# A decoder layer on eight cores: order of the first loads, of V's copies, of P V and scores, and the weights of the last down-projection

## The diff under test

In the opening, GpSimd loads only the first Q and K weights at once; V's weights and the second group of x wait until the first group of x has landed. For later groups, S comes ahead of Q, and the copies of V out of PSUM come behind the next group's whole norm. Within an attention item, P V of two items earlier is put directly ahead of the scores, and both portions of filler follow. The last transposes of attention go between matmuls of the output projection. In the last third of down, half of the weights are loaded into OB's free columns while gate and up still run, the rest when gate and up are done, and both groups use them; the last group is split into two spans of 256 columns with norms of their own.

```diff
+SPANS = [(t, 0, GT) for _ in range(2) for t in range(4)] + [(0, 0, GT), (1, 0, GT), (2, 0, GT), (3, 0, 256), (3, 256, GT)]
+NSPAN = len(SPANS)
...
                 i = len(self.items) - 1
+                self.later()
+                if i >= LAG:
+                    self.pv(i - LAG, boundary)
                 self.step("qk", i)
                 if i >= 1 and self.items[i - 1].masks:
                     self.step("mk", i - 1)
                 self.fill(each / 2)
-                self.later()
-                if i >= LAG:
-                    self.pv(i - LAG, boundary)
+                self.rest_of_output()
                 self.fill(each / 2)
-                self.rest_of_output()
...
             self.step("x", tg, 0)
-            for n in waiting:
+            for n in waiting[:2]:
                 self.step("ev", n)
             self.step("x", tg, 1)
-            waiting = [self.begin(gq), self.begin(gk)]
+            for n in waiting[2:]:
+                self.step("ev", n)
             if tg == 0:
+                waiting = [self.begin(gq), self.begin(gk)]
                 for i in range(NK):
                     for n in waiting:
                         self.step("mm", n, i, i + 1)
                 self.step("S", tg, self.bank())
+                waiting.append(self.whole(gv[0], False))
+                self.step("B", tg, self.bank())
+                waiting += [self.whole(x, False) for x in gv[1:]]
             else:
-                self.step("mm", waiting[0], 0, NK)
-                self.release(waiting[0])
                 self.step("S", tg, self.bank())
-                self.step("mm", waiting[1], 0, NK)
-                self.release(waiting[1])
-            waiting.append(self.whole(gv[0], False))
-            self.step("B", tg, self.bank())
-            waiting += [self.whole(x, False) for x in gv[1:]]
+                waiting = [self.whole(gq, False)]
+                self.step("B", tg, self.bank())
+                waiting += [self.whole(x, False) for x in [gk] + gv]
...
-        while self.due:
+        self.banks = list(range(8))
+        self.rest = groups[12:]
+        for _ in range(3):
+            self.fill(8)
             self.later()
-        self.all_transposes()
+        self.flush()
         self.step("xb")
-        self.banks = list(range(8))
-        self.rest = tail
-        self.flush()
...
+                if half == 1 and t == 2 and f % 2:
+                    self.step("lw", (f - f0) // 2)
...
+    def last_third(self):
+        for d in range(7, NK):
+            self.step("lw", d)
+        fo = []
+        for sid in range(10, NSPAN):
+            tg, c0, c1 = SPANS[sid]
             for d in range(NK):
+                self.whole(Dense("d", d, tg, [], count=14, k0=2, cols=(c0, c1), sid=sid))
+                self.square_last()
+                if sid > 10 and d == 1:
+                    self.step("S", sid - 1, self.bank())
+                if sid > 10 and d == 3:
+                    self.step("B", sid - 1, self.bank())
+                    fo += [(sid - 1, x) for x in range(NK)]
+                if fo:
+                    self.step("fo", *fo.pop(0))
+                if fo and sid == 12:
+                    self.step("fo", *fo.pop(0))
+            self.sums_out()
+        for f in fo:
+            self.step("fo", *f)
+        self.step("S", NSPAN - 1, self.bank())
+        self.step("B", NSPAN - 1, self.bank())
+        for d in range(NK):
+            self.step("fo", NSPAN - 1, d)
...
+        def load_kept(d):
+            if d == 0:
+                POOL.wait_ge(s_dg, last_in[0] + 1)
+            if d == 8:
+                POOL.wait_ge(s_dg, last_in[1] + 1)
+            for h in range(2):
+                f0 = (THIRDS[2][0] + 7 * h) * 128
+                c = d // 8 * 1024
+                POOL.dma_start(out=OB[:, d % 8 * 2 + h, c:c + 896], in_=wd[d][:, f0:f0 + 896]).then_inc(s_wl[d], 16)
+
...
-        for r in range(NSLOT + 1):
-            load(r)
+        last_in = [max(n for n, grp in enumerate(groups) if grp.kind == "u" and grp.tg // 2 == h) for h in range(2)]
+        load(0)
+        load(1)
...
+        POOL.wait_ge(s_x[0][3], 16)
+        for r in range(2, NSLOT + 1):
+            load(r)
...
         def x_load(tg):
+            if tg == 1:
+                SP.wait_ge(s_x[0][3], 16)
```

More of the change, by code:

```diff
@@ L83 @@
     bank: int = 0
+    cols: tuple = (0, GT)
+    sid: int = -1
     seq: int = 0
@@ L425, in outproj_a @@
             r = self.piece("wo", d)
-            groups += [Dense("o", d, tg, [r]) for tg in range(2)]
-        head, tail = groups[:12], groups[12:]
+            groups += [Dense("o", d, tg, [r], sid=4 + tg) for tg in range(2)]
         for grp in groups:
@@ L432, in outproj_a @@
         self.sums = []
-        self.rest = head
+        self.rest = groups[:12]
         self.all_transposes()
@@ L437, in outproj_a @@
         self.flush()
-        while self.due:
+        self.banks = list(range(8))
+        self.rest = groups[12:]
+        for _ in range(3):
+            self.fill(8)
             self.later()
-        self.all_transposes()
+        self.flush()
         self.step("xb")
-        self.banks = list(range(8))
-        self.rest = tail
-        self.flush()
         self.sums_out()
         self.hooks = []
+        assert not self.transposes and not self.due
     def square_last(self):
         grp = self.groups[-1]
-        which = 2 if grp.kind == "d" else 1
-        self.step("sq", which, grp.tg, grp.a)
+        self.step("sq", grp.sid, grp.a)
         self.sums_out()
         if grp.a:
-            self.sums.append((which, grp.tg, grp.a))
+            self.sums.append((grp.sid, grp.a))
     def sums_out(self):
@@ L464, in outproj_b @@
             r = self.piece("wo", d)
-            groups += [Dense("o", d, tg, [r]) for tg in (2, 3)]
+            groups += [Dense("o", d, tg, [r], sid=4 + tg) for tg in (2, 3)]
         self.stretch(groups)
@@ L487, in ffn @@
         h2 = [(tg, k) for k in range(NK) for tg in (2, 3)] if half == 0 else []
-        fo = [(0, d, tg) for d in range(NK) for tg in (0, 1)] if half == 1 else []
+        fo = [(8 + tg, d) for d in range(NK) for tg in (0, 1)] if half == 1 else []
         sid = 6 if half == 0 else 8
@@ L539, in ffn @@
-            self.sums_out()
-        if half == 1:
-            self.step("S", 11, self.bank())
-            self.step("B", 11, self.bank())
-            for d in range(NK):
-                self.step("fo", 1, d, 3)
+            if half == 1 and t == 2:
+                self.last_third()
+                break
+            for d in range(NK):
+                r = self.piece("wd", d, t)
+                pair = [Dense("d", d, tg, [r], count=f1 - f0, k0=t, sid=8 + tg) for tg in tgs]
+                self.final[r] = id(pair[1])
+                for grp in pair:
+                    self.whole(grp)
+                    if t == 2:
+                        self.square_last()
@@ L627, in build_nc @@
     nlam = const("nlam", [128, 1], F32)
-    vv = const("vv", [128, 12, 4], F32)
-    rst = const("rst", [128, 12, 4], F32)
+    vv = const("vv", [128, NSPAN, 4], F32)
+    rst = const("rst", [128, NSPAN, 4], F32)
     rr = const("rr", [128, 2, 4], F32)
@@ L646, in build_nc @@
     s_w = [sem(f"s_w{i}") for i in range(NSLOT + 1)]
+    s_wl = [sem(f"s_wl{d}") for d in range(NK)]
     s_xa = [sem(f"s_xa{d}") for d in range(NK)]
@@ L694, in build_nc @@
             diff_seq[j] = len(diff_seq) + 1
-    ac_done = [15, 30, 45, 60, 90, 90, 120, 120, 150, 150, 165, 180]
+    ac_done = [15, 30, 45, 60, 90, 90, 120, 120, 150, 150, 165, 180, 195]
     n_sum = {"q": s_qke, "k": s_qke, "v": s_vev, "o": s_x2, "d": s_x2, "g": s_sil, "u": s_glu}
@@ L707, in build_nc @@
             if grp.kind == "o" or grp.kind == "d" and grp.k0 == 2:
-                x2_at[1 if grp.kind == "o" else 2, grp.tg, grp.a] = grp.seq
+                x2_at[grp.sid, grp.a] = grp.seq
             if kind == "v":
@@ L735, in pv_place, with tile_of, acc_of, rbc_of @@
         return (5 + m, q * 130) if q < 3 else (7, m * 130)
-    def tile_of(tg, d):
-        return X2[:, d, (tg % 2) * GT:(tg % 2 + 1) * GT]
+    def tile_of(tg, d, c0=0, c1=GT):
+        return X2[:, d, tg % 2 * GT + c0:tg % 2 * GT + c1]
+    def acc_of(sid):
+        tg, c0, c1 = SPANS[sid]
+        return acc_in[tg % 2][:] if sid < 4 else rbc[:, 2 + tg % 2, c0:c1]
+    def rbc_of(sid):
+        tg, c0, c1 = SPANS[sid]
+        return rbc[:, tg if sid < 4 else tg % 2, c0:c1]
+    def kept(d, f):
+        return OB[:, d % 8 * 2 + f // 7, d // 8 * 1024 + f % 7 * 128:d // 8 * 1024 + (f % 7 + 1) * 128]
     def score_bank(i, m):
@@ L775, in dense @@
                 take(grp.bank, n_sum[grp.kind], grp.seq)
+                if not grp.pieces and grp.sid == 10:
+                    PE.wait_ge(s_wl[grp.a], 32)
                 if grp.first:
@@ L780, in dense @@
                 inputs(n, grp, i)
-                w = slot(grp.pieces[i // 8 % 2 if grp.kind == "v" else 0])
```

(71 more changed lines are left out.)

## The program it belongs to

```python
def reference(x, ...):                        # x: 8 x 2048 x 2048 float32
    h = rmsnorm(x, attn_norm_w)
    qa, ka, va, qs, ksw, vs = split(h @ w_in)
    oa = diff_attention(qa, ka, va, ...)      # 8 heads, two softmax maps each, causal, ALiBi,
                                              # their difference times V (128 wide), RMSNorm per head
    ob = swa_sink_attention(qs, ksw, vs, sinks)  # 16 heads, window 128, a sink in each softmax
    x = x + concat([oa, ob]) @ w_out
    h = rmsnorm(x, ffn_norm_w)
    x = x + (silu(h @ w_gate) * (h @ w_up)) @ w_down   # 2048 -> 5632 -> 2048
    return rmsnorm(x, final_norm_w)
```

## Baseline

| | before |
|---|---|
| time, median of three | 2963.93 us |
| the profiled execution: time, span of its slowest core | 2964.21 us, 2962.8 us |
| spans of the eight cores | 2958.2 to 2962.8 us |
| TensorE matmul busy | 2866.8 us (97%) |
| VectorE, ScalarE, GpSimd busy | 863.0, 678.7, 239.2 us |
| mean DMA rate of the core | 88 GB/s |

### One profiled run, no edit

How to read it: one execution, slowest core, us unless ns; L and a number is a source line. 1 busy time by engine, 2 the same in 40 slices (tenths; PEclk the granted TensorE clock), 3 DMA queues, 4 the chain that set the end, 5 groups by cost and what they waited for, 6 DMA issues and landing times.

```text
span 2962.8 us, 43492 instructions; the slowest of 8 cores (2958.2 to 2962.8 us)
## 1 busy us (share of the span) xinstructions
PE 2866.8 (97%) x16364; PEld 1396.3 (47%) x16364; DVE 863.0 (29%) x1895; ACT 678.7 (23%) x1205; POOL 239.2 (8%) x419
## 2 busy tenths in 40 slices
PE   5899999999988999999999999999999999999997
PEld 2655465644644444444444444444444444444443
DVE  4435434455354452212111211142212111111125
ACT  3377666545341111000000000021000000000011
POOL 1001000000010101000000000001000000000011
PEclk9899999999999999999999999999999999999998
DMA  8220111111136696644444444445984444444478
GB/s 235 53 37 16 23 23 23 23 30 30 30 88 147 127 220 137 128 74 76 79 77 73 79 79 76 72 77 106 181 171 74 78 79 77 75 77 79 75 115 195
DMA packets 89754, 259.95 MB, mean 88 GB/s; under 512 B 9040, under 2 KB 9168, under 8 KB 89552
## 3 DMA queue, kind: packets, MB, share of 16 engines
q0 software_dynamic: 51264, 181.43, 37.7%
q1 hardware_dynamic: 38288, 75.74, 8.4%
HBM read 413.37 MB, written 25.17 MB: 148 GB/s over the span
## 4 chain that ended last, share of the span: by engine, by line
PE 93%; DVE 3%; DMA 2%; issue 1%; ACT 1%; POOL 0%; DVEq 0%; SPq 0%; ACTq 0%; POOLq 0%
PE ps L791 80%; PE ps L785 5%; PE ps L836 4%; PE ps L810 3%; DMA stage<-xT 1%; DVE acc_in L1008 1%; PE ps L851 1%; DMA wr<-wd 0%; PE ps L860 0%; PE ps L869 0%; ACT pT L903 0%; DVE ost L1095 0%; DVE obf L1129 0%; DVE X L1153 0%; POOL rq L1287 0%
## 5 line engine op out<-in xcount | busy, mean ns | idle before, releaser
L791 PE MATMUL ps<-OB,wr 128*128 128x512 bf16 x6656 | 1444.3, 380 | 0.3 <-ACT OB L947 0.3
L791 PEld LDWEIGHTS ps<-OB,wr 128*128 128x128 bf16 x6656 | 651.9, 98 | 784.6 <-issue 5.6
L791 PE MATMUL ps<-act,wr 128*128 128x512 bf16 x2816 | 609.7, 379 | 1.9 <-DMA wr<-wd 1.8
L791 PE MATMUL ps<-hT,wr 128*128 128x512 bf16 x1664 | 473.6, 390 | 41.1 <-DVE hT L1015 35.3
L940 ACT ACTIVATE sg<-ps 128x512 f32<-128x512 f32 x176 | 105.1, 597 | 1509.4 <-PE ps L791 1509.4
L791 PEld LDWEIGHTS ps<-act,wr 128*128 128x128 bf16 x2816 | 275.3, 98 | 334.6 <-issue 3.8
L903 ACT ACTIVATE pT<-ps,bias 128x512 bf16<-128x512 f32 (+3 forms) x662 | 377.9, 631 | 222.3 <-PE ps L810 218.2
L1043 DVE TENSOR_TENSOR act<-sg,ps 128x512 bf16<-128x512 f32 x176 | 121.1, 688 | 1044.0 <-PE ps L791 1044.0
L1059 DVE TENSOR_TENSOR X<-ps,X 128x512 f32<-128x512 f32 x224 | 155.0, 692 | 510.8 <-PE ps L791 510.8
L791 PEld LDWEIGHTS ps<-hT,wr 128*128 128x128 bf16 x1664 | 146.8, 99 | 203.8 <-issue 104.3
L836 PE MATMUL ps<-Vd,pT 128*128 128x130 bf16 x1806 | 142.3, 220 | 5.2 <-DVE ost L1095 5.2
(11 more groups left out here) (84 smaller groups left out, 935.8 us busy)
## 6 DMA issues: line engine op xcount, KB each, us to landing
wr<-wg POOLq DMA_DIRECT2D x88, 512.0 KB, 6.0
wr<-wu POOLq DMA_DIRECT2D x88, 512.0 KB, 6.0
wr<-wd POOLq DMA_DIRECT2D x64, 480.0 KB, 5.6
wr<-wd POOLq DMA_DIRECT2D x48, 448.0 KB, 6.0
stage<-xT SPq DMA_DIRECT2D x16, 1024.0 KB, 17.1
wr<-wo POOLq DMA_DIRECT2D x32, 512.0 KB, 7.9
out<-X SPq DMA_DIRECT2D x64, 256.0 KB, 7.7
wr<-wi POOLq DMA_DIRECT2D x26, 512.0 KB, 5.3
```

What stands on the lines that cost most here:

```text
L791: ins = PE.matmul(out=ps[:, grp.bank, :], lhsT=w[:, i * 128:(i + 1) * 128], rhs=rhs[:, i, c:c + GT], start=(i == 0), stop=(i == grp.count ...
```

## On the chip

New time over old: 0.9913, so faster.

The changed kernel takes 2937.6 us against 2963.31 us before: the ratio is 0.9913 (95% interval 0.9895 to 0.993), 25.7 us less. The direction was right, but 2916 us and the range of 2894 to 2932 us were not. The profiled execution has a span of 2936.2 us (2962.8 us before).

A forecast was written before the change was run, and what follows sets the result against it. The prediction took TensorE, busy 97% of the span, as the bound. Opening 28, end of attention 9, tail 11 and order 2 sum to 50 us; 2 given back leave 48 saved: 2916 us, range 2894 to 2932.

The forecast's parts named there:

- about 24 us a group: Opening: expected time of a token group after the change, against 32 us before; the same work at full clock is 23.4 us.
- The 35.3 us of waiting for the normalised x: Opening: TensorE's longest total wait in the profile before, cited in support of the gain per group.
- the opening's sum: Opening: 24 us from three groups and 4 us from loading x first, together 28 us saved.
- 8 us from each of three: Opening: three token groups each get 8 us shorter, 24 us saved.
- 4 us for the first x: Opening: group 0 starts some 12 us earlier, most of it turning into a wait for V's weights; 4 us saved.
- the end of attention: Between 850 and 920 us: filler over the last transposes removes a wait and part of the slow clock; 9 us saved.
- the order of P V and scores: Attention items: P V ahead of scores leaves the count of matmul switches unchanged; 2 us saved, within 10 either way.
- the tail: End of the kernel: weight waits go and the closing products work on half the columns; together 11 us saved.
- The strongest way to the other side: Attention: P V behind its mask delays some 330 items by 0.3 us, adding 99 us: 3015 us; chance of slower 0.03.
- the wait of 6.4 us for the last head: End of attention: TensorE's longest wait for a transposed head, 6.4 us, which filler was to take away.
- where 8 were forecast: Tail: 16 closing VectorE products of 512 columns take 12.02 us; half the columns save about 8 us.
- 2.8 us of waits for weights: Tail: waits for weights of 2.8 us (18.00 less 15.18) go.

## Afterwards

### Why the prediction was partly right and mostly too large

**The main cause of the measured gain is the opening: V's copies behind the norm, and S and B early, together.** ScalarE used to copy V of one group between the two halves of the next group's norm, so the norm could not end before the last V product, and TensorE idled for it at every group's start. Behind the norm, the copies no longer hold it, and with B right behind Q the copy of B does not hold it either: groups 2 and 3 fell from about 31.5 us each to 23.1 and 22.8 us, the granted clock in them rose to 1.00 from 0.84 and 0.89, and attention starts 17.7 us earlier (138.27 us instead of 155.97 us). Neither move does it alone. With V's copies alone put back the kernel took 2961.8 us instead of 2937.6 us, a group 34.55 us, and attention started at 163.14 us, later than before the change. With S and B of the later groups alone put back behind Q and V's first product it took 2945.0 us, a group 28 to 30 us, and attention started at 145.42 us. The forecast counted both moves in, and its "about 24 us a group", worked out as busy time times the clock, was right for these two groups. The 35.3 us of waiting for the normalised x that it set beside them are those of the whole kernel; 10.8 us lie in groups 1 to 3.

The Trainium skill, page "TensorE: Matmul & The Clock Gate", section "What's actually happening", says that the clock of the array is gated according to how busy it has been lately. The trace agrees: with the idle time at the groups' starts the clock was 0.84, a mean of stretches at its two levels of 2.4 and 1.2 GHz, and without it 1.00.

**The step that failed by most is the opening's sum, "8 us from each of three" groups and 4 us for the first x, 28 us together: it brought 17.7 us.** That is 10.3 of the some 22 us by which the forecast was too large; the end of attention has 6.5 us, the order of P V and scores about 4 us and the tail 2.4 us. Groups 2 and 3 gave their 8 us each. Group 1 and the first x together gave only about 1 us: group 1's last V product ended at 92.2 us, where it had ended at 93.3 us before. Two things took the rest.

The first x came 11.5 us earlier, but TensorE then waited 8.8 us for V's weights, which are now loaded later. The forecast named this wait and left 4 us; with all first loads at once again the kernel took 2941.07 us, so loading x first is worth 3.5 us. That term was about right.

Group 1 failed by another thing that stands ahead of the squares in ScalarE's order, which the forecast did not look at: the copy of B of group 0, behind V's first product. The squares of group 1 start only behind that copy, at 48.9 us, and TensorE runs out of V products first: it idles 7.2 us for their sum, at a clock of 0.78 from 58.7 to 82 us. The late weights are not the cause of these 7.2 us, which are the same with all first loads at once. With B put ahead of V's first product the kernel took 2933.24 us, the wait fell to 4.2 us, and then the squares waited for x itself.

On the 8.8 us: the Trainium skill, page "DMA: Bandwidth & Descriptors", section "Issuing engines are not separate DMA queues", says that transfers started by different engines run on the same 16 DMA engines and interleave. The trace agrees: V's weights, issued at 25.4 us beside the second group of x, were there for the first product only at 42.0 us, with a DMA share of 1.02 from 33.2 to 58.7 us.

**P V ahead of the scores: the small net hid two effects of some 10 us.** The forecast argued that the count of switches between kinds of matmul stays as it was, and expected 2 us less, within 10 either way. With the scores put first again the kernel took 2935.8 us, so the new order costs 1.8 us: the sign was wrong, and that the size lay within the allowance was luck. In the six differential units the order costs 9.5 us (422.65 against 413.11 us with scores first), and 1.35 us on the way to the first window output. There the last items of each job are short and masked on VectorE, and P V now comes before the next scores and half the filler instead of after them; so TensorE reaches P V before the mask is done. With the masks left out and the new order kept the stretch took 412.82 us. The strongest way to the other side named this chain, P V behind its mask, and priced it at 99 us for all items; it strikes only some masked items, 0.4 us each in the six units (7.7 us in 18 waits), and 8.1 us in 8 waits elsewhere.

In the window units the order gains: the middle stretch is 129.34 us against 133.92 us with scores first, and the last window outputs and last differential units take 131.58 us against 136.70 us. In the middle stretch of the trace before, the start of a transpose comes on average 0.11 us, and that of a P V 0.05 us, later behind a 512-column matmul than the next 512-column matmul does; over 23 transposes and 45 P V the two come to 4.7 us more than in the trace after, about the whole difference of 4.55 us. These pauses are not there any more; why the new order has none was not tested.

**End of attention: 2.5 us instead of 9.** Matmuls of the output projection were to fill the wait of 6.4 us for the last head, at full speed. The timeline of the kernel after shows what came in its place:

```profile
895.39 1.07 PE L871 MATMUL ps<-Vd,pT 128*128 128x130 bf16 x16
...
900.70 3.57 PE L825 MATMUL ps<-OB,wr 128*128 128x512 bf16 x8 [4.24 <-DVE ost L1131]
```

The filler itself waits 4.24 us for VectorE to finish reading the last P V (ost), then eight matmuls take 3.57 us, 0.45 us each where others start 0.22 us apart: the lower of the clock's two levels, 1.2 GHz, behind the idle time. So the 6.4 us wait went as forecast, but another of 4.2 us, with the slow clock behind it, took its place, and that is where the forecast 9 us failed. By the code the wait is for a bank of PSUM: the plan goes back to eight banks there, three of which hold P V. That reading comes from the code and this one wait; a run with another bank was not made. Earlier, 2.0 us go in waiting for VectorE, which itself waits for the residual x (X). From the transposed head at 847.86 us to this point TensorE is busy 46.65 us of 52.84 us at a clock of 0.95; before, up to the last head's transposes, it was 47.24 us of 55.65 us at 0.93.

**Tail: 8.6 us instead of 11.** From the end of the last product to the end of the span it was 23.7 us (2939.07 to 2962.8) and is 16.3 us (2919.95 to 2936.2), 7.5 us less where 8 were forecast. The last 16 products of the norm show most of it, before and after:

```profile
2948.07 10.69 DVE L1153 SCALAR_TENSOR_TENSOR X<-X,par,rbc 128x512 f32<-128x512 f32 x16 [4.30 <-ACT rbc L988]
```

```profile
2925.26 0.39 ACT L1024 ACTIVATE rbc<-ps 128x256 f32<-128x256 f32 x1 [4.21 <-PE ps L905]
2925.82 6.42 DVE L1190 SCALAR_TENSOR_TENSOR X<-X,par,rbc 128x256 f32<-128x256 f32 x16 [3.18 <-ACT rbc L1024]
```

They take 6.42 us where 512 columns took 10.69 us, 4.3 us less: half the columns cost 60%, not half. The other 3.1 us come from the norm ahead of them, which now spans 256 columns. The other term was 2.8 us of waits for weights. The trace before puts only 1.8 of these 2.8 idle us down to weights; they went, but from the output projection to the last product the kernel is only 1.2 us faster, with an S and a B of the additional span in that stretch. The parts of the tail were not run apart.

### What to carry to other kernels

When an engine works through a fixed order, look at everything that stands ahead of the late work in that order, copies and small spreads too, and ask what each waits for: freeing one moves the group's start only as far as the next: V's copies without B, or B without V's copies, brought a part of the gain or lost it. Bringing a consumer (P V) closer to its producer costs where the work between them, here a mask, takes longer than what is left to do in between: the window units, where every item is masked, show no such wait, and the short masked items of the differential units 0.4 us each. So price it at the shortest items. A load moved ahead is worth only what the loads moved behind it don't give back.

### What the runs showed that was not expected

Pauses between matmuls can be invisible as idle time. A 512-column matmul is shown with 0.38 us, but starts follow each other 0.22 us apart, so a pause of up to about 0.16 us lies under its shown end. Before, the middle of the window units was busy 133.44 us of 133.89 us, and still 4.55 us could be had there; only the distances between starts showed it.
